# Gate projection of an encoder trunk: one accumulation over 36 columns, or two on separate column halves

**Profile.** One profiled execution on the slowest core, in us unless ns is written; L12 is line 12 of the kernel. 1 busy time (PEld: TensorE's weight loads), 2 busy tenths in 40 slices (PEclk: granted clock), 3 DMA queues, 4 the chain that ended last, 5 costly groups with the idle time before them and its releaser, 6 DMA issues.

```text
span 1275.7 us, 29199 instructions; the slowest of 8 cores (1264.5 to 1275.7 us)
## 1 busy us (share of the span) xinstructions
PE 1196.8 (94%) x8531; PEld 641.2 (50%) x8690; DVE 885.6 (69%) x1647; ACT 762.5 (60%) x1560; POOL 330.6 (26%) x508
## 2 busy tenths in 40 slices
PE   4848889998999999999999999999999999999998
PEld 2413456455554555445554455455554555445553
DVE  4486776845788468884699578974789468984445
ACT  3645667555665666755776556654765666657540
POOL 5114241244311232122221232122221241222313
PEclk9978989999999999999999999999999999999999
DMA  8999673497884556566464656646464546557473
GB/s 172 212 231 189 163 124 109 120 199 219 209 239 122 171 155 190 150 221 201 135 204 135 202 164 197 182 134 191 142 213 128 181 152 186 152 200 214 131 235 115
DMA packets 125671, 222.90 MB, mean 175 GB/s; under 512 B 22272, under 2 KB 24080, under 8 KB 125264
## 3 DMA queue, kind: packets, MB, share of 16 engines
q1 hardware_dynamic: 104304, 197.17, 50.4%
q0 software_dynamic: 20464, 22.59, 12.0%
q10 hardware_dynamic: 752, 1.27, 0.3%
HBM read 201.24 MB, written 40.17 MB: 189 GB/s over the span
## 4 chain that ended last, share of the span: by engine, by line
PE 76%; issue 7%; DVE 6%; ACT 4%; DMA 3%; POOL 1%; DVEq 0%; ACTq 0%; POOLq 0%; SPq 0%; another core or an unknown queue 0%
PE ps_B L761 39%; PE ps_B L931 9%; PE ps_B L943 8%; PE ps_B L771 6%; PE ps_B L856 5%; PE ps_B L872 2%; DVE sb_CA L1289 1%; DVE sb_aqT L1360 1%; DMA sb_ring<-w_all 1%; PE ps_B L752 1%; DMA sb_xin<-x_p 1%; DMA wscr<-sb_ring 1%; PE ps_B L745 1%; DMA sb_scr<-x_p 1%; PE ps_B L820 1%
## 5 line engine op out<-in xcount | busy, mean ns | idle before, releaser
L761 PE MATMUL ps_B<-sb_hT,sb_ring 128*128 128x512 bf16 x2719 | 656.2, 383 | 19.2 <-DVE sb_hT L1204 4.3
L761 PEld LDWEIGHTS ps_B<-sb_hT,sb_ring 128*128 128x128 bf16 x2816 | 263.4, 98 | 291.5 <-issue 26.3
L1141 ACT ACTIVATE sb_PT<-ps_B 128x512 bf16<-128x512 f32 x280 | 167.1, 603 | 68.7 <-PE ps_B L856 68.1
L1289 DVE SCALAR_TENSOR_TENSOR sb_CA<-sb_zr,sb_cpack,sb_CA 128x512 f32<-128x512 bf16 x192 | 151.4, 789 | 22.0 <-POOL sb_zr L1557 6.6
L771 PE MATMUL ps_B<-sb_ring,sb_hT 128*128 128x512 bf16 x500 | 124.3, 389 | 13.8 <-DVE sb_mixT L1308 7.3
L1643 POOL TENSOR_TENSOR sb_mixT<-sb_scr 128x512 bf16<-128x512 f32 x60 | 82.1, 1368 | 208.1 <-DVE sb_scr L1502 174.6
L1084 ACT ACTIVATE sb_thg<-ps_B,sb_bfm_h 128x512 bf16<-128x512 f32 x120 | 83.4, 696 | 64.6 <-PE ps_B L761 62.5
L943 PE MATMUL ps_B<-sb_ring,sb_mixT 128*128 128x512 bf16 x486 | 115.3, 379 | 2.4 <-POOL sb_mixT L1643 0.9
L1502 DVE SCALAR_TENSOR_TENSOR sb_scr<-sb_thg,ps_B 128x512 f32<-128x512 bf16 x116 | 77.9, 684 | 52.9 <-PE ps_B L931 46.9
L856 PEld LDWEIGHTS ps_B<-sb_aqT,sb_KTr 128*128 128x128 bf16 x1120 | 82.8, 98 | 59.5 <-issue 5.6
L856 PE MATMUL ps_B<-sb_aqT,sb_KTr 128*128 128x128 bf16 x1120 | 106.7, 220 | 3.0 <-ACT sb_thg L1084 2.9
(11 more groups left out here) (259 smaller groups left out, 1837.0 us busy)
## 6 DMA issues: line engine op xcount, KB each, us to landing
sb_ring<-wscr SPq DMA_DIRECT2D x476, 256.0 KB, 3.5
sb_ring<-w_all POOLq DMA_DIRECT2D x68, 256.0 KB, 8.8
wscr<-sb_ring SPq DMA_DIRECT2D x68, 256.0 KB, 8.3
sb_xin<-x_p SPq DMA_DIRECT2D x30, 512.0 KB, 4.9
sb_ybuf<-x_p SPq DMA_DIRECT2D x56, 256.0 KB, 3.9
y_p<-sb_ybuf SPq DMA_DIRECT2D x56, 256.0 KB, 2.7
v_p<-sb_stage SPq DMA_DIRECT2D x8, 256.0 KB, 2.4
k_p<-sb_KTr POOLq DMA_DIRECT2D x2, 1024.0 KB, 6.0
```

Of the source, the lines that this page charges most:

```text
L761: i = pe.matmul(bank(s)[:, 0:NT], lhsT=wv[:, kc, :], rhs=hTv[p][:, kc, 0:NT], start=(kc == 0), stop=(kc == 7))
L1141: act.activation(out=PT[:, nb * 512:(nb + 1) * 512], in_=bank(s)[:, :], func=AF.Exp, scale=0.125) \
L1289: dve.scalar_tensor_tensor(out=acc, in0=zr[z][:, jt:jt + 512], scalar=cw[:, ch * 4 + jt:ch * 4 + jt + 1], in1=acc, op0=ALU.mult, op1=ALU.a ...
```

**Timings so far.**

| | before |
|---|---|
| time, median of 3 runs (lowest to highest) | 1279.33 us (1278.94 to 1279.55) |
| span of the profiled execution, slowest core (all cores) | 1275.7 us (1264.5 to 1275.7) |
| mean granted TensorE clock, medians of the two dies | 0.986, 0.985 |
| TensorE matmul busy | 1196.8 us (94%) |
| TensorE weight load busy | 641.2 us (50%) |
| VectorE busy | 885.6 us (69%) |
| ScalarE busy | 762.5 us (60%) |
| GpSimd busy | 330.6 us (26%) |
| share of TensorE in the chain that ended last | 76% |
| share of VectorE / ScalarE / DMA in that chain | 6% / 4% / 3% |
| mean DMA rate | 175 GB/s |

**Task.**

```python
h = rms_norm(x, norm_g)                                   # D_MODEL = 1024
z = jnp.einsum("btd,de->bte", h, w_in) + b_in
mq, mk, mv, mo, mz, mi, mf, aq, ak, av, az, gm, ga = jnp.split(z, points, axis=-1)
...
b = jnp.cumsum(jax.nn.log_sigmoid(fg), axis=1)            # fg = mf, ig = mi
logw = jnp.where(causal, b[:, :, None, :] - b[:, None, :, :] + ig[:, None, :, :], -jnp.inf)
m_t = jnp.maximum(b + m[:, None, :], jnp.max(logw, axis=2))
```

**Patch.** The eight matmuls of `gt` now go to two places of the same bank: the even blocks of input channels accumulate at partitions 0 to 35 and the odd ones at partitions 64 to 99, each a chain of four. ScalarE reads partitions 0 to 35 at once, adding both gates' biases, into `RR`; a new VectorE instruction adds partitions 64 to 99 to that. The Copy of the forget gates and the constant `nbg` are gone. Exp and Ln move to a new step `ge`, which stands 1.2 positions later in the list (1.0 for the small tile), and wait for the VectorE sum; the scans wait for it too.

```diff
-        light += [(g0, ("gt", i)), (g0 + 3.1, ("sc", i, 0, 0)), ...
+        light += [(g0, ("gt", i)), (g0 + 1.2, ("ge", i)), (g0 + 3.1, ("sc", i, 0, 0)), ...
...
-    light += [(g0, ("gt", SM))] + ...
+    light += [(g0, ("gt", SM)), (g0 + 1.0, ("ge", SM))] + ...
...
TensorE
                     for kc in range(8):
-                        i = pe.matmul(bank(s)[0:36, 0:NT], lhsT=wgv[:, kc, :], rhs=hTv[p][:, kc, 0:NT], start=(kc == 0), stop=(kc == 7))
+                        r = 64 * (kc % 2)
+                        i = pe.matmul(bank(s)[r:r + 36, 0:NT], lhsT=wgv[:, kc, :], rhs=hTv[p][:, kc, 0:NT], start=(kc < 2), stop=(kc > 5))
                     i.then_inc(*tick("p_gate", t))
...
ScalarE
-                    act.activation(out=R1v[sm][:, 0:NT], in_=bank(s)[0:4, 0:NT], func=AF.Identity, bias=bg[:, 0:1],
+                    act.activation(out=RRv[sm][0:36, 0:NT], in_=bank(s)[0:36, 0:NT], func=AF.Identity, bias=bg,
                                    scale=1.0).then_inc(*tick("a_R1", t))
-                    act.activation(out=R2v[sm][:, 0:NT], in_=bank(s)[32:36, 0:NT], func=AF.Copy) \
-                        .then_inc(*tick("a_R2", ("c", t), ends=[room(s)]))
-                    W.wait_ge(*at("a_R2", ("c", t)))
-                    act.activation(out=R2v[sm][:, 0:NT], in_=R2v[sm][:, 0:NT], func=AF.Exp, bias=nbg[:, 0:1],
+                elif kind == "ge":
+                    W.wait_ge(*at("d_R", t))
+                    act.activation(out=R2v[sm][:, 0:NT], in_=RRv[sm][32:36, 0:NT], func=AF.Exp,
                                    scale=-1.0).then_inc(*tick("a_R2", ("e", t)))
...
VectorE
+                elif kind == "gt":
+                    W.wait_ge(*at("a_R1", t))
+                    dve.tensor_tensor(out=RRv[sm][0:36, 0:NT], in0=RRv[sm][0:36, 0:NT], in1=bank(s)[64:100, 0:NT], op=ALU.add) \
+                        .then_inc(*tick("d_R", t, ends=[room(s)]))
...
-                        W.wait_ge(*at("a_R2", t)); W.wait_ge(*at("a_R1", t))
+                        W.wait_ge(*at("a_R2", t)); W.wait_ge(*at("d_R", t))
```

More of the change, by code:

```diff
@@ L283, in plan @@
         g0 = at[("fm", i, "aq", 0)] - 0.5 if i else at[("fm", 0, "mk", 0)] + 2.5
-        light += [(g0, ("gt", i)), (g0 + 3.1, ("sc", i, 0, 0)), (g0 + 4.6, ("sc", i, 0, 1)), (g0 + 6.1, ("sc", i, 0, 2)),
+        light += [(g0, ("gt", i)), (g0 + 1.2, ("ge", i)), (g0 + 3.1, ("sc", i, 0, 0)), (g0 + 4.6, ("sc", i, 0, 1)), (g0 + 6.1, ("sc", i, 0, 2)),
                   (g0 + 7.6, ("gc", i, 0))]
@@ L309, in plan @@
     g0 = at[("fm", 0, "mk", 0)] + 2.55
-    light += [(g0, ("gt", SM))] + [(g0 + 2.1 + k, ("sc", SM, gi, k)) for k in range(3) for gi in range(2)]
+    light += [(g0, ("gt", SM)), (g0 + 1.0, ("ge", SM))] + [(g0 + 2.1 + k, ("sc", SM, gi, k)) for k in range(3) for gi in range(2)]
     light += [(g0 + 7.5, ("gc", SM, 0)), (g0 + 7.5, ("gc", SM, 1))]
@@ L506, in build_pass @@
         bmz = sb("bmz", [128, 4], F32)
-        nbg = sb("nbg", [4, 1], F32)
         mhalf = sb("mhalf", [128, 4], F32)
@@ L587, in build_pass @@
         gqk, relc, gx = cpack[:, 88:90], cpack[:, 90:98], cpack[:, 98:106]
-        bg, stm = cpack[0:4, 106:108], cpack[0:4, 108:110]
+        bg, stm = cpack[0:36, 106:107], cpack[0:4, 108:110]
         convin = cpack[:, 110:158].rearrange("p (c g r) -> p c g r", c=8, g=2)
@@ L1163, in vector_program @@
             dve.tensor_scalar(out=bfm_h[:], in0=bfm, scalar1=0.5, scalar2=None, op0=ALU.mult)
-            dve.tensor_scalar(out=nbg[:], in0=bg[:, 1:2], scalar1=-1.0, scalar2=None, op0=ALU.mult)
             dve.tensor_scalar(out=relc, in0=relc, scalar1=-1.0, scalar2=None, op0=ALU.mult)
@@ L1817 @@
     b_fm = np.concatenate([b_in0[c:c + 512].reshape(4, 128).T for c in fm_cols], axis=1)
-    b_g = np.stack([b_in0[2560:2564], b_in0[2564:2568]], axis=1)
+    b_g = np.zeros((36, 1), np.float32)
+    b_g[0:4, 0], b_g[32:36, 0] = b_in0[2560:2564], b_in0[2564:2568]
     b_tm = np.broadcast_to(np.concatenate([b_in0[c:c + 512] for c in (1024, 3592)])[None, :], (128, 1024))
```

**Effect.** The kernel now needs 1.4% more time.

| | before | after |
|---|---|---|
| time, median (lowest to highest) | 1279.44 us (1278.94 to 1280.6, 4 runs) | 1297.22 us (1296.26 to 1297.32, 4 runs) |
| ratio after / before, 95% interval | | 1.014, 1.0128 to 1.0152 |
| span of the profiled execution | 1275.7 us | 1295.6 us |
| TensorE matmul busy | 1196.8 us | 1195.6 us |
| VectorE busy | 885.6 us | 890.6 us |

The account below looks back on a forecast made before the run. The prediction took TensorE to bound the kernel where the change acts. It summed 1279.3 - 6.5 (paired gate matmuls) + 1.5 (stalls) = 1274.3 us and predicted 1274.5 us, range 1270 to 1281.5 us.

Parts of the forecast that it names:

- TensorE bounds the kernel there: At the gate matmuls: TensorE busy 94% of the span, 76% of the chain of waits, never idle ahead of a gate matmul.
- The pairs take the time of one matmul: Gate matmuls on separate column halves stream two at once: a tile's gate takes 0.9 us instead of 1.83.
- I count 6.5 us: Gain over 8 tiles: 7.3 us if pairing works fully, counted as 6.5 us as pairs may start staggered; most reaches the end.
- the slack there as 0.44 us: Attention rows written at L1480 end at 378.68 us, TensorE transposes them at 379.12; less slack with TensorE 0.9 us earlier.
- VectorE's additional instruction costs 0.7 us a tile and a wait for ScalarE's read: VectorE gains one instruction per tile, about 0.7 us, and must wait at it, in order, until ScalarE's gate read ends.
- I give back 1.5 us in all for such stalls: Loss allowed over the whole kernel, 1.5 us, for VectorE's added instruction and wait delaying the attention rows TensorE transposes.
- off the path: ScalarE loses the Copy at the gates, 8 x 0.59 us, claimed to lie off the path.
- The way to the other side, 1285 us: Pairs do not overlap; VectorE's wait and sum delay TensorE's transposes in most tiles: about 1285 us. Slower by over 0.2%: 0.14.

**Why the prediction was wrong.**

The measured outcome is 1.4% slower (1297.22 against 1279.44 us, ratio 1.0128 to 1.0152), where a gain of 5 us and a range of 1270 to 1281.5 us were given. The main cause is a round trip between two engines that each execute a list in order. ScalarE's Exp waits for VectorE's sum of the two halves. VectorE reaches that sum 3.1 us after ScalarE's read of the gates has ended, and ScalarE idles 2.3 us. VectorE then idles 1.8 us for ScalarE's Ln, and its first scan starts 8.77 us after the gate instead of 6.47. TensorE then waits up to 1.7 us for a PSUM bank that VectorE reads behind the scans (`hmT`), and up to 0.8 us for the masked products `SW`. From the second gate on each tile loses 1.8 to 2.5 us. With everything kept but Exp's wait for the sum, 1.8 to 2.0 us of that were gone in each of five tiles. With the sum moved up in VectorE's list alone, same work and same dependences, the kernel took 1285.99 us, and from the third gate to the eighth each tile took at most 0.5 us more than before: the place of that one instruction is worth 11 of the 17.8 us.

Step by step:

- TensorE bounds the kernel there, being 94% busy, never idle ahead of a gate matmul and waiting little otherwise: misleading. From 510 to 1090 us its waits sum to only 3.8 us, but that doesn't say how soon behind the gate it would have to wait if it came earlier. With only the matmuls put in pairs, and the odd half left out, the time was 0.9989 of before (0.9967 to 1.0012).
- The pairs take the time of one matmul, so 0.9 us a tile less: right. The gate went from 1.83 to 0.98 us, a factor of 1.87. The Trainium skill (TensorE: Matmul & The Clock Gate, "Measured speedup vs the span model") states a speedup of 2.38 for three column tiles of 32 columns. This trace, with two of 36, agrees in kind with its 1.87.
- "I count 6.5 us" of that at the end: failed. With only the matmuls in pairs the saving from gate to gate was 0 to 0.2 us in four of five tiles and 0.7 in one. TensorE came to the transposes of the attention rows `ha` 0.86 us earlier and waited there for VectorE. The prediction named the slack there as 0.44 us, from the end of `ha` to the transposes, and did not limit the gain by it. Even that is too much: a waiting TensorE still starts 0.26 us after `ha` ends, so less than 0.2 us could be won. With these transposes one position later, 0.3 to 0.4 us a tile remained at the end; a wait for `SW` took the rest.
- VectorE's additional instruction costs 0.7 us a tile and a wait for ScalarE's read, ahead of `ha`: the instruction took 0.69 us, but it stands behind `ha` in VectorE's list (in the seventh tile `ha` ended 3.19 us after the gate before and after the change), and VectorE never waited for the read: it still had earlier steps to do when the read ended. The prediction looked at the hand-over from ScalarE to VectorE and left out the one back, to Exp, and the next, to the scans.
- "I give back 1.5 us in all for such stalls": this is the term that failed. The stalls cost what the pairs would have saved, nearly 7 us, and 17.8 us more.
- ScalarE loses the Copy "off the path": incomplete. The four gate instructions of ScalarE ran right behind each other, and the change put Exp and Ln later in the list. With one read-out, one accumulation and no sum, this later place alone cost 0.8 to 1.0 us a tile (ratio 1.0086, 1.0061 to 1.011).
- The way to the other side, 1285 us: it supposed that the pairs don't overlap and that TensorE's transposes wait for VectorE's sum. Neither was the cause: the pairs overlap, and a wait for `ha` of 0.5 us is there with or without the sum.

Two things are not settled. From the first gate to the second the kernel after loses 4.0 us, more than in any later tile. A wait of 2.6 us of TensorE for the small tile's sum is new there, but it can account for little: before, TensorE waited 2.2 us for ScalarE one group of matmuls later, and the group behind both waits starts 12.1 us after the first gate before and 12.7 us after (medians over the cores). Two more groups of the prompt tile on, the kernel after is 2.0 us late (28.9 against 26.9 us), and the kernel with Exp and Ln later but without pairs and sum is as late (28.9 us). For the other 2 us the granted clock is a candidate: its mean in this stretch was 0.90 before, 0.88 after and 0.87 with the sum moved up. Single cores of the kernel before with 0.92 or 0.93 took 161.8 or 161.9 us, and cores of the other two with 0.86 or 0.87 took 168.4 to 169.7 us. Whether the lower clock is the cause or a result of the waits was not tried. And with the sum moved up the kernel is still 0.5% slower (1.0037 to 1.0067), while the five stretches from the third gate to the eighth are together only 1.3 us longer (-0.1, 0.1, 0.5, 0.4 and 0.4); most of the rest lies before the second gate (168.8 against 163.6 us) and behind the eighth (176.3 against 174.8), and was not tried.

**What to carry to other kernels.**

A shorter group of matmuls is worth no more than the slack of the next thing that TensorE waits for: look behind the group for the closest producer before counting the saving, and take off the slack what the hand-over itself takes (here 0.44 us less 0.26 us). When a step that was one engine's becomes a chain over two engines that run in list order, price each hand-over by where the receiving engine stands in its list at that moment, not by the instruction's length, and follow it to the next consumer. Where the tiles repeat, compare distances between the same instruction of successive tiles; here they agreed within 0.2 us over the cores, against several us in the whole time.

**What the runs showed of the hardware that was not expected.**

Eight matmuls of 36 columns by 512 elements in two chains at partitions 0 and 64 of one PSUM bank took 0.98 us to the next group, with all eight weight loads inside that time (0.55 us in the row of the weight loads, against 1.41 us in one chain):

```profile
965.73 0.55 PEld L752 LDWEIGHTS ps_B<-sb_hT,sb_wg 128*36 128x36 bf16 x8 [0.42 <-issue]
```

ScalarE's read of 36 partitions took as long as that of 4 (0.67 against 0.68 us), so reading the additional partitions cost no time. The table load ahead of each Ln took 1.28 us, of the 2.9 us between the sum's end and the scan. The Trainium skill (ScalarE: Activation LUTs, "What ACT_TABLE_LOAD costs") puts the load at about 1283 ns and adds a drain of about 1380 ns for each switch. The trace agrees with the load, 1283 ns in all 8 rows ahead of Ln. It shows no such drain around it: at the seventh gate after the change the load starts 0.07 us after Exp ends, and Ln starts 0.02 us after the load ends; here the measurement decides. When TensorE waited for VectorE's `ha`, its transposes started 0.25 to 0.26 us after `ha` ended.
